# Moving the third chunk's squarings, alternating the projections of two chunks, and issuing the first weight behind one fill less

## What was changed

The three squarings of chunk 2 move from ahead of the first convolution to behind the first statistics of chunk 0, and the norm and transposes of chunk 2 follow later still. Two B blocks of chunk 1 move up behind those of chunk 0, the other two to the end of that pass. The A blocks of chunks 0 and 1 alternate in the list. GpSimd zeroes one of two `ubf` buffers after the first weights are issued, not before. The fourth B weight is issued ahead of chunk 2's x tiles. The 32 extra matmuls of `keep_warm` are dropped. Two small loads go to SyncE's queue, two transposes of chunk 1 (and the later ones as the condition says) are evicted by another engine. The simulation gets a transfer rate of its own for `spread` and a `lag` for two loads; neither adds an instruction.

```diff
@@ -62,7 +63,7 @@
     LAT = 140.0
     TABLE = 1283.0
     DMA_NS = 2000.0
-    DMA_RATE = 320.0
+    DMA_RATE = (320.0, 170.0)
 
     def __init__(self):
         self.ops = []
...
@@ -154,8 +155,9 @@
             o.beg = t
             free[e] = t + c
             if o.dma is not None:
-                server = max(server, t + c) + o.nbytes / self.DMA_RATE
-                o.end = server + self.DMA_NS
+                k = o.dma[:2] == "u4"
+                server[k] = max(server[k], t + c) + o.nbytes / self.DMA_RATE[k]
+                o.end = server[k] + self.DMA_NS + o.lag
             else:
                 o.end = t + c
             order.append(o)
...
@@ -552,7 +555,7 @@
                 xn_n["i"] += 1
                 xn_slot[(i, t)] = (xn[s], f"xn{s}")
             ap, key = xn_slot[(i, t)]
-            dma(eng, ap[0:nt, :], x_src(kind, row, nt), writes=[key], pool=f"{key}_{eng}", n=1, after=after)
+            dma(eng, ap[0:nt, :], x_src(kind, row, nt), writes=[key], pool=f"{key}_{eng}", n=1, after=after, lag=lag)
 
     load_xn(0)
     for (i_, ch) in enumerate(CHUNKS):
@@ -561,12 +564,11 @@
     memset("dve", ident_f, 0.0, ["ident_f"])
     P.add("pool", lambda e: e.affine_select(out=ident_f, in_=ident_f, compare_op=ALU.not_equal, fill=1.0,
                                             base=0, pattern=[[-1, 128]], channel_multiplier=1), writes=["ident_f"])
-    for n in range(2):
-        memset("pool", ubf[n], 0.0, [f"ubh{n}"] + [f"ub{n}_{c}" for c in range(4)])
+    memset("pool", ubf[0], 0.0, ["ubh0"] + [f"ub0_{c}" for c in range(4)])
     memset("pool", zb, 0.0, ["zh"] + [f"z{c}" for c in range(4)])
     dma("act", g1row, g1, writes=["g1row"], pool="c")
-    dma("act", prm, prm_in, writes=["prm"], pool="c")
-    dma("act", wc_s, wc4, writes=["wc_s"], pool="c")
+    dma("sp", prm, prm_in, writes=["prm"], pool="c")
+    dma("sp", wc_s, wc4, writes=["wc_s"], pool="c")
     for c in range(4):
         dma("pool", wA[c].rearrange("p k n -> p (k n)"), wina[c], writes=[f"wA{c}"], pool="wa", n=4, after=["xn0", "zh"])
         if c == 0:
@@ -582,6 +584,7 @@
         P.add("pool", lambda e, s=s: e.affine_select(out=i32s, in_=i32s, compare_op=ALU.not_equal, fill=1.0,
                                                      base=-32 * s, pattern=[[-1, 32]], channel_multiplier=1),
               writes=["i32s"])
+    memset("pool", ubf[1], 0.0, ["ubh1"] + [f"ub1_{c}" for c in range(4)], after=["i32s"])
     for c in range(3):
         dma("pool", wB[c].rearrange("p k n -> p (k n)"), winb[c], writes=[f"wB{c}"], pool="wb", n=4, after=["xn0"])
     cp("dve", ident_b, ident_f, ["ident_f"], ["ident_b"])
@@ -655,16 +658,7 @@
 
     def T1(i, t):
         kind, col, nt, row = CHUNKS[i][2][t]
-        trans(hn_of[(1, i, t)], nt, hT[i % 2][:, :, col:col + nt], f"hT{i % 2}_{t}", dve=(i < 2))
-
-    def keep_warm(count, after):
-        def f(e):
-            ins = None
-            for m in range(4):
-                ins = e.matmul(ps[:, 0, 128 * m:128 * m + 128], lhsT=ident_b, rhs=ident_b, start=True, stop=True)
-            return ins
-        for _ in range(count):
-            P.add("pe", f, reads=["ident_b"], writes=["ps0"], after=after, c=228.0, name="warm").pos = 10 ** 6
+        trans(hn_of[(1, i, t)], nt, hT[i % 2][:, :, col:col + nt], f"hT{i % 2}_{t}", dve=(i == 0 or (i, t) == (1, 2) or (i >= 4 and t == 2)))
 
 
     tmp_n = {"i": 0}
...
@@ -882,21 +873,25 @@
         root(st1, t, t + 1, "st1")
         hn1(0, t)
         T1(0, t)
-    load_xn(2, eng="pool", after=["wA0"])
-    dma("pool", wB[3].rearrange("p k n -> p (k n)"), winb[3], writes=["wB3"], pool="wb", n=4, after=["wA0"])
+    dma("pool", wB[3].rearrange("p k n -> p (k n)"), winb[3], writes=["wB3"], pool="wb", n=4, after=["wA0"], lag=4000.0)
+    load_xn(2, eng="pool", after=["wA0"], lag=5000.0)
     setup_rest()
     for t in range(3):
         sq1(1, t)
         root(st1, t, t + 1, "st1")
-    for c in range(4):
-        stA(0, c)
-        if c == 0:
-            keep_warm(8, [f"ps{a_bank[(0, 0)]}"])
-    halo(0)
+    stA(0, 0)
     setup_cb()
     for t in range(3):
         hn1(1, t)
         T1(1, t)
+    stA(0, 1)
+    stA(1, 0)
+    stA(0, 2)
+    stA(1, 1)
+    stA(0, 3)
+    stA(1, 2)
+    stA(1, 3)
+    halo(0)
     setup_wc()
     for c in range(4):
         setup_L(c)
@@ -949,18 +944,12 @@
             load_xo(0, 1)
             load_xo(0, 2)
         if i == 0:
-            for c in range(4):
-                stA(1, c)
             halo(1)
             for c in range(4):
                 stB(0, c)
             bconv_state(0)
-            for t in range(3):
-                sq1(2, t)
-            root(st1, 0, 3, "st1")
-            for t in range(3):
-                hn1(2, t)
-                T1(2, t)
+            stB(1, 0)
+            stB(1, 1)
         conv(i, 0)
         conv(i, 1)
         if o1:
@@ -976,6 +965,10 @@
             stA(i + 1, 1)
         stats(i, 0)
         stats(i, 1)
+        if i == 0:
+            for t in range(3):
+                sq1(2, t)
+            root(st1, 0, 3, "st1")
         if t2:
             root(st2, 0, 3, "st2")
         ln_root(i, 0)
@@ -989,9 +982,11 @@
         if o1:
             stA(i + 1, 3)
             halo(i + 1)
+        if i == 0:
+            for t in range(3):
+                hn1(2, t)
+                T1(2, t)
         if i == 1:
-            stB(1, 2)
-            stB(1, 3)
             bconv_state(1)
             for t in range(3):
                 sq1(3, t)
@@ -1029,15 +1024,14 @@
         if n2 and i > 1:
             for t in range(3):
                 sq1(i + 2, t)
-        if i != 1:
-            stB(max(i, 1), 2 if i else 0)
+        if i > 1:
+            stB(i, 2)
         if t2:
             T2(i - 2, 2)
         center(i, 2)
         center(i, 3)
-        if i != 1:
-            stB(max(i, 1), 3 if i else 1)
         if i > 1:
+            stB(i, 3)
             bconv_state(i)
         stats(i, 2)
         stats(i, 3)
@@ -1052,6 +1046,9 @@
             sq2(i - 1, 0)
         ln_rec(i, 3)
         ln_fin(i, 3)
+        if i == 0:
+            stB(1, 2)
+            stB(1, 3)
         if n2 and i > 1:
             hn1(i + 2, 0)
         if o1:
```

More of the change, by code:

```diff
@@ L38 @@
 class Op:
-    __slots__ = ("eng", "fn", "dma", "all", "deps", "sem", "val", "cost", "table", "nbytes", "pos", "name", "beg", "end")
+    __slots__ = ("eng", "fn", "dma", "all", "deps", "sem", "val", "cost", "table", "nbytes", "pos", "name", "beg", "end", "lag")
     def __init__(self, eng, fn, dma, cost, table, nbytes, name):
@@ L53, in __init__ @@
         self.pos = 0
+        self.lag = 0.0
         self.beg = 0.0
@@ L122, in schedule @@
         table = None
-        server = 0.0
+        server = [0.0, 0.0]
         for op in self.ops:
@@ L486, in fsz, with dma @@
         return n
-    def dma(eng, out, in_, reads=(), writes=(), pool="m", n=4, after=()):
+    def dma(eng, out, in_, reads=(), writes=(), pool="m", n=4, after=(), lag=0.0):
         i = dcount.get(pool, 0)
@@ L491, in dma, with memset @@
         nb = out.shape[0] * fsz(out) * (2 if pool == "u4" else 4)
-        return P.add(eng, lambda e: e.dma_start(out=out, in_=in_), reads=reads, writes=writes, after=after,
+        op = P.add(eng, lambda e: e.dma_start(out=out, in_=in_), reads=reads, writes=writes, after=after,
                      dma=f"{pool}{i % n}", c=600.0 if eng == "pool" else 450.0, nbytes=nb, name=f"dma {pool}")
-    def memset(eng, ap, val, writes):
-        P.add(eng, lambda e: e.memset(ap, val), writes=writes, c=100.0 + 0.9 * fsz(ap), name="memset")
+        op.lag = lag
+    def memset(eng, ap, val, writes, after=()):
+        P.add(eng, lambda e: e.memset(ap, val), writes=writes, after=after, c=100.0 + 0.9 * fsz(ap), name="memset")
     TABLES = {AF.Silu: "silu", AF.Tanh: "silu", AF.Sqrt: "sqrt"}
@@ L544, in build, with load_xn @@
     xn_slot = {}
-    def load_xn(i, eng="sp", early=False, after=()):
+    def load_xn(i, eng="sp", early=False, after=(), lag=0.0):
         for t, (kind, col, nt, row) in enumerate(CHUNKS[i][2]):
@@ L686, in mm8 @@
         return f
-    a_bank = {}
     def stA(i, c):
@@ L695, in stA @@
         P.add("pe", mm8(bg, n, wA[c], 0, i), reads=[f"wA{c}"] + hk, writes=[f"ps{bg}"], c=8 * (n / 2.4 + 9), name=f"A{i}{c}g")
-        a_bank[(i, c)] = bv
         P.add("pe", mm8(bv, n, wA[c], 128, i), reads=[f"wA{c}"] + hk, writes=[f"ps{bv}"], c=8 * (n / 2.4 + 9), name=f"A{i}{c}v")
@@ L709, in halo, with spread @@
         cp("pool", ub[q][:, :, 0:30], ub[p][:, :, n:n + 30], [f"ubh{p}"] + [f"ub{p}_{c}" for c in range(4)], [f"ubh{q}"])
-    def spread(i):
+    def spread(i, after=()):
         p = i % 2
@@ L716, in spread @@
                 dma("sp", U[32 * s:32 * s + 32, q].rearrange("p c n -> p (c n)"), ubf[p][32 * q:32 * q + 32, 8 * s:8 * s + 4 * UW],
-                    reads=[f"ubh{p}"] + [f"ub{p}_{c}" for c in range(4)], writes=[f"{nm}_{s}{q}"], pool="u4", n=16)
```

(1 more changed line is left out.)

## What the kernel has to compute

```python
def _layer(x, buf_a, buf_b, buf_f, ...):
    h = _rmsnorm(x, norm_mix_g)
    proj = jnp.einsum('ntd,dc->ntc', h, w_in)            # 1024 -> 2560
    a_val, a_gate, b_gate, c_gate, b_in = jnp.split(proj, ...)
    u = a_val * jax.nn.sigmoid(a_gate)                   # group A
    ua, nbuf_a = _causal_dwconv(u, buf_a, w_conv_a)      # width 31
    ya = jax.nn.silu(_head_layernorm(ua + b_conv_a, gn_a_g, gn_a_b)) * beta_a
    z = c_gate * b_in                                    # group B
    zb, nbuf_b = _causal_dwconv(z, buf_b, w_conv_b)      # width 3
    yb = b_gate * zb * beta_b
    x = x + jnp.einsum('ntc,cd->ntd', jnp.concatenate([ya, yb], axis=-1), w_out)
    h = _rmsnorm(x, norm_ffn_g); up = jnp.einsum('ntd,df->ntf', h, w_up)
    upc, nbuf_f = _causal_dwconv(up, buf_f, w_conv_f)    # width 3
    gate, val = jnp.split(upc, 2, axis=-1)
    x = x + jnp.einsum('ntf,fd->ntd', jax.nn.silu(gate) * val, w_down)
```

## Baseline

| | before |
|---|---|
| median of 3 runs | 807.81 us (805.62 to 808.6) |
| profiled execution, its time | 808.75 us |
| its span on the slowest core | 807.2 us (cores 802.2 to 807.2) |
| TensorE busy | 771.1 us, 96% |
| VectorE busy | 562.1 us, 70% |
| ScalarE busy | 410.1 us, 51% |
| GpSimd busy | 212.1 us, 26% |
| chain that ended last, share of TensorE | 83% |

### Its profile

The page is one execution under the profiler, slowest core; times in us unless marked ns, Lnnn a source line. Parts: engine busy times, 40 slices in busy tenths (PEclk is TensorE's granted clock), DMA queues, the critical chain, the costliest instruction groups (busy, mean ns, idle before and its releaser), DMA issues.

```text
span 807.2 us, 15170 instructions; the slowest of 8 cores (802.2 to 807.2 us)
## 1 busy us (share of the span) xinstructions
PE 771.1 (96%) x4990; PEld 404.6 (50%) x5048; DVE 562.1 (70%) x641; ACT 410.1 (51%) x649; POOL 212.1 (26%) x281
## 2 busy tenths in 40 slices
PE   6869999999999999999999999999999999999996
PEld 3646555556565554444444544544445444444443
DVE  5645686857787676789989999999999905323332
ACT  4236779496756476565555555645555403111112
POOL 7002111102141221353443444444434400000000
PEclk9989999999999999999999999999999999999999
DMA  8989952652698683232232232322321463522211
GB/s 189 173 217 196 212 148 80 160 161 63 149 193 229 125 203 131 39 50 42 31 58 32 34 55 31 44 47 31 54 32 29 95 170 107 206 105 105 78 71 62
DMA packets 31108, 85.42 MB, mean 106 GB/s; under 512 B 10131, under 2 KB 10643, under 8 KB 30886
## 3 DMA queue, kind: packets, MB, share of 16 engines
q1 hardware_dynamic: 23108, 55.18, 22.8%
q0 software_dynamic: 7488, 28.84, 22.7%
q10 hardware_dynamic: 434, 0.42, 0.2%
HBM read 80.90 MB, written 19.71 MB: 125 GB/s over the span
## 4 chain that ended last, share of the span: by engine, by line
PE 83%; DMA 5%; issue 4%; DVE 3%; ACT 2%; POOL 1%; SPq 1%; DVEq 0%; ACTq 0%; POOLq 0%
PE ps L1108 35%; PE ps L1316 19%; PE ps L683 14%; PE ps L850 6%; DMA arena<-xp 4%; PE ps L737 3%; PE ps L1148 2%; ACT arena L504 2%; DVE arena L508 2%; PE ps L1340 1%; PE ps L648 1%; SPq L492 1%; DVE arena L513 1%; PE ps L759 1%; POOL arena L492 1%
## 5 line engine op out<-in xcount | busy, mean ns | idle before, releaser
L1108 PE MATMUL ps<-arena 128*128 128x512 bf16 x1375 | 304.8, 378 | 2.7 <-DVE arena L508 0.7
L504 ACT ACTIVATE arena<-arena 128x168 f32<-128x168 f32 (+8 forms) x224 | 155.6, 700 | 238.6 <-DVE arena L513 134.0
L508 DVE SCALAR_TENSOR_TENSOR arena<-ps,arena 128x1020 f32<-128x1020 f32 (+2 forms) x200 | 234.3, 1191 | 17.2 <-ACT arena L504 8.7
L1108 PEld LDWEIGHTS ps<-arena 128*128 128x128 bf16 x1408 | 135.0, 97 | 163.3 <-issue 1.6
L508 DVE SCALAR_TENSOR_TENSOR arena<-arena 128x168 f32<-128x168 f32 (+11 forms) x217 | 186.7, 866 | 41.0 <-POOL arena L804 17.3
L683 PE MATMUL ps<-arena 128*128 128x384 bf16 (+1 forms) x960 | 161.9, 328 | 12.7 <-ACT arena L504 7.9
L1316 PE MATMUL ps<-arena 128*128 128x512 bf16 x689 | 151.2, 379 | 0.8
L513 POOL TENSOR_TENSOR arena<-arena 128x1020 bf16<-128x1020 f32 (+2 forms) x88 | 118.2, 1344 | 112.6 <-DVE arena L508 86.1
L513 DVE TENSOR_TENSOR arena<-ps,arena 128x512 f32<-128x512 f32 (+4 forms) x99 | 61.0, 619 | 107.0 <-PE ps L1316 82.0
L504 ACT ACTIVATE arena<-ps,arena 128x1020 f32<-128x1020 f32 (+2 forms) x112 | 109.3, 986 | 51.0 <-PE ps L1108 50.7
L683 PEld LDWEIGHTS ps<-arena 128*128 128x128 bf16 x960 | 93.6, 100 | 73.1 <-issue 21.9
(11 more groups left out here) (47 smaller groups left out, 250.3 us busy)
## 6 DMA issues: line engine op xcount, KB each, us to landing
arena<-xp SPq DMA_DIRECT2D x26, 512.0 KB, 5.4
arena<-wup POOLq DMA_DIRECT2D x22, 512.0 KB, 6.4
arena<-arena SPq DMA_DIRECT2D x96, 104.0 KB, 4.2
x2d<-arena SPq DMA_DIRECT2D x17, 512.0 KB, 4.7
arena<-x2d SPq DMA_DIRECT2D x17, 512.0 KB, 5.8
yp<-arena SPq DMA_DIRECT2D x15, 512.0 KB, 2.6
arena<-wdn POOLq DMA_DIRECT2D x11, 512.0 KB, 6.3
arena<-xp POOLq DMA_DIRECT2D x6, 512.0 KB, 22.4
```

The costliest lines, as they stand in the source:

```text
L504: P.add("act", lambda e: e.activation(out=out, in_=in_, func=func, **kw), reads=reads, writes=writes, after=after, c=c - 60.0, table=TABLE ...
L508: P.add("dve", lambda e: e.scalar_tensor_tensor(out=out, in0=in0, scalar=scalar, in1=in1, op0=op0, op1=op1), reads=reads, writes=writes, c ...
L1108: ins = e.matmul(ps[:, b, :], lhsT=wv[:, k, 128 * gv:128 * gv + 128], rhs=h2T[:, k, c0:c0 + 512], start=(k == 0), stop=(k == 7))
```

## Forecast, written ahead of the run

TensorE was taken as the limit over most of the span, with time to gain at 49 to 69 us. 10.4 + 1 - 2 - 1.5, about 8 us, gave 800 us, range 795 to 806.

## Timing with the edit

The edit hardly moved the run time (-0.19%).

| | before | after |
|---|---|---|
| median of 20 runs | 806.72 us | 805.51 us |
| ratio after/before | | 0.9981 (95% interval 0.9973 to 0.9988) |
| profiled execution, its time | 808.75 us | 805.02 us |
| its span, slowest core (all cores) | 807.2 us (802.2 to 807.2) | 803.5 us (800.4 to 803.5) |
| TensorE busy | 771.1 us | 770.4 us |

The change makes the kernel faster, by 1.2 us or 0.19%. About 8 us, 1.0%, was forecast. In some executions the cores of one half of the chip show a lower granted clock and take longer; all times here are of executions without that.

What follows compares the result with a forecast made beforehand.

Steps and rivals of the forecast that it cites:

- ScalarE's squarings hold TensorE, 10.4 us with the clock loss: Between 49 and 69 us: TensorE idles 6.13 and 0.73 us for ScalarE, slow clock loses 1.4 and 2.1 us; all recoverable.
- The B blocks of both chunks then run on without a gap: From 49 us: squarings out of ScalarE's queue and an earlier fourth B weight let B blocks run on; secures the 10.4 us.
- The clock comes back: At 50 to 60 us, granted clock 0.66: matmuls there ran slowly, 1.4 and 2.1 us lost, counted as regained.
- About 1 us gained at the start, about 2 lost with the warming matmuls that were dropped: At the start: one fill fewer before the first weight gains about 1 us; projection blocks without warming may lose about 2.
- The half clock that was feared: Early projection blocks: without the 2.45 us of warming matmuls they may run at half clock, costing about 2 us.
- 1.5 us lost on the third chunk's later norm: Before the third chunk's projection: squarings share ScalarE with the layer norms and their chain is needed there; 1.5 us allowed.
- Nothing later takes the gain back: After the start: TensorE is the limit there, so nothing later should take back the gain of about 8 us.

## Afterwards

### Why the prediction was half right: one wait was taken out, and another put in

The main cause why 1.2 us came and not 8: the change took away TensorE's wait for ScalarE at 49 us (6.1 and 0.7 us, with the half clock behind it) and put a wait of 12.3 us in its place, because in TensorE's queue the first convolution now stood ahead of three projection blocks of group B. These blocks had their inputs by 49.0 us; the convolution's data, which the transfers called the spread bring, came at 61. With the one line undone that gives the spread its own modelled transfer rate, and nothing else, the blocks ran first, the wait was gone, and the kernel took 800.78 us instead of 805.51.

The 1.2 us themselves are not what was left of the forecast gain. When the first output projection started, the changed kernel was later than before on seven of eight cores, in the median by 1.6 us. It gained behind that, where TensorE's waits from 106 to 290 us shrank from 2.4 to 5.1 us a core to 0.2 to 0.6. Which part of the change did that was not tried.

The steps of the prediction, one by one:

- *ScalarE's squarings hold TensorE, 10.4 us with the clock loss.* The waits on ScalarE went as forecast, but the term was too large for the squarings alone. With only the squarings moved and held back, TensorE still idled 5.75 us before 58 us, 4.38 of it for the fourth B weight. The change also issues that weight earlier: it landed at 49.0 us, so that this limit was gone too.
- *The B blocks of both chunks then run on without a gap.* This is the step that failed: 12.3 us of gap stood there. The step took the order of the list, with B blocks ahead of the convolution, for the order of TensorE's queue. The queue is made by a simulation. In the changed one the 16 spread transfers get a transfer queue to themselves, take about 12 us in it, and end before the fourth B weight; on the chip they took 25 us from the first issue to the last landing, and ended 12 us behind that weight. The x tiles had a part in this: with them issued after the spread the convolution started at 54.8 us instead of 61.1, about half of the wait.
- *The clock comes back.* It did not. TensorE stopped at 48.8 us; the granted clock was 1.00 from 49 to 52 us, 0.52 from 52 to 55, and 0.50, which is the lower level of 1.2 GHz, from 55 to 61, when TensorE did nothing. Then 8 matmuls of 384 columns took 2.74 us where 1.47 is their usual time. The Trainium skill, *TensorE: Matmul & The Clock Gate*, part 1, says that the lower clock is the default and that activity releases the upper one; the trace agrees.
- *About 1 us gained at the start, about 2 lost with the warming matmuls that were dropped.* Together these were to cost 1 us and instead gave some: the first weight was issued 1.5 us earlier, and TensorE finished the same blocks 0.4 to 3.4 us earlier on every core, 2.0 in the median. The half clock that was feared did show on some cores (granted 0.83 from 20 to 30 us on the slowest, 1.00 before on the same core). No run has the warming matmuls alone, so the two terms stay unseparated.
- *1.5 us lost on the third chunk's later norm.* No such wait is seen: of the chunk's transposes none waited over 0.5 us for its input, and the squarings ran from 69.6 us without waiting.
- *Nothing later takes the gain back.* Nothing did; later stretches gave the gain there is, as said above.

With the convolution in its place the kernel took what was predicted, 800.8 against 800 us, but that is a coincidence: the terms of the sum were not these. There a squaring of the fourth chunk held ScalarE for 8.3 us and TensorE for 6.3; with that one held back as well the kernel took 795.91 us, 1.27% below before. So the mechanism of the forecast is real; that one more squaring cost 4.9 us.

The change has parts that no run takes alone: the alternating A blocks, the evictions on another engine, the two small loads on SyncE's queue.

That all transfers share the same engines was seen in these runs: a share of 1.04 with x tiles and spread in flight, and the spread sooner with the tiles held. The change's simulation, in which the spread has a transfer queue that nothing else uses, leaves this sharing out. The Trainium skill, *DMA: Bandwidth & Descriptors*, "Issuing engines are not separate DMA queues", says that transfers started by different engines run on the same 16 transfer engines and interleave; the runs agree.

### What to carry to other kernels

When a simulation orders the queues, a change to its costs is a change to the kernel: find out from the trace when each transfer really lands, and which operation stands first in the in-order queue at that time, before counting a removed wait as gained. Behind a wait look for the next input that would have been late, here a weight at 58 us and a spread at 61; the gain ends there. An operation that waits for a load should not stand ahead of evictions that TensorE needs; place it by the measured landing, or tie it to something that comes after it. And compare the kernels at a mark in the middle: a total that is a little better can hide a stretch that got worse.

### What the runs showed of the hardware

While weights and x tiles were in flight, transfers of 104 KB from buffer to buffer took 7.4 to 16.2 us to land, and 16 of them 25 us in all. Their issue on one queue alone took 10 us, 0.6 us apiece. When the x tiles were held back, the convolution that needs these transfers began 6.2 us sooner.
